# Seven block products for eight in two projections of the mixer, and the recurrence's decay as an exponential

**Trace summary.** The page is one execution under the profiler, slowest core; times in us unless marked ns, Lnnn a source line. Parts: engine busy times, 40 slices in busy tenths (PEclk is TensorE's granted clock), DMA queues, the critical chain, the costliest instruction groups (busy, mean ns, idle before and its releaser), DMA issues.

```text
span 2345.5 us, 54675 instructions
## 1 busy us (share of the span) xinstructions
PE 2320.3 (99%) x23796; PEld 2026.3 (86%) x23796; DVE 1538.3 (66%) x3133; ACT 548.4 (23%) x1280; POOL 413.3 (18%) x483
## 2 busy tenths in 40 slices
PE   8999999999999999999999999999999999999999
PEld 8999888899999998888999988568888889556558
DVE  7886775388778767662897786446666665147652
ACT  2101030111011010301110201235555554032341
POOL 1111000011111110001122520034444441100000
PEclk9999999999999999999999999999999999999999
DMA  7555454445555554545455322013333334212212
GB/s 280 195 181 196 167 194 150 159 177 181 198 180 183 184 200 153 214 145 178 167 193 181 131 86 82 27 36 59 58 59 60 59 58 100 97 54 90 72 36 72
DMA packets 169454, 310.22 MB, mean 132 GB/s; under 512 B 108992, under 2 KB 134768, under 8 KB 135296
## 3 DMA queue, kind: packets, MB, share of 16 engines
q1 hardware_dynamic: 165024, 278.02, 36.6%
q0 software_dynamic: 4192, 28.72, 3.4%
HBM read 293.06 MB, written 13.63 MB: 131 GB/s over the span
## 4 chain that ended last, share of the span: by engine, by line
PE 94%; DVE 3%; ACT 1%; issue 1%; DMA 1%; SPq 0%; POOL 0%; DVEq 0%; ACTq 0%; POOLq 0%
PE psum L704 28%; PE psum L1080 21%; PE psum L1141 12%; PE psum L1249 6%; PE psum L722 6%; PE psum L1352 4%; PE psum L1341 3%; PE psum L1354 2%; PE psum L1328 1%; PE psum L1443 1%; PE psum L1051 1%; DVE arena L2806 1%; PE psum L1369 1%; PE psum L1604 1%; PE psum L1439 1%
## 5 line engine op out<-in xcount | busy, mean ns | idle before, releaser
L704 PE MATMUL psum<-arena,ring 128*128 128x256 f32 (+1 forms) x2864 | 675.4, 395 | 8.4 <-DMA ring<-in_weights 8.1
L704 PEld LDWEIGHTS psum<-arena,ring 128*128 128x128 f32 x2864 | 541.9, 190 | 129.8 <-issue 56.5
L1080 PE MATMUL psum<-arena 128*128 128x128 f32 x2560 | 325.0, 275 | 0.0
L1080 PEld LDWEIGHTS psum<-arena 128*128 128x128 f32 x2560 | 305.1, 192 | 0.0
L1080 PE MATMUL psum<-arena,ring 128*128 128x128 f32 x1920 | 253.6, 275 | 0.0
L1080 PEld LDWEIGHTS psum<-arena,ring 128*128 128x128 f32 x1920 | 233.9, 192 | 0.2
L2365 DVE TENSOR_TENSOR arena<-ring 128x1024 f32<-128x1024 f32 x136 | 171.0, 1257 | 38.8 <-PE psum L1141 34.8
L1141 PE MATMUL psum<-arena 128*128 128x128 f32 x1408 | 184.7, 275 | 0.0
L1141 PEld LDWEIGHTS psum<-arena 128*128 128x128 f32 x1408 | 170.7, 192 | 0.0
L2387 DVE SCALAR_TENSOR_TENSOR arena<-arena 128x256 f32<-128x256 f32 x336 | 164.1, 529 | 5.1
L1352 PE MATMUL psum<-arena 64*64 64x64 f32 x2560 | 159.1, 223 | 5.0 <-DVE arena L2806 3.1
(11 more groups left out here) (338 smaller groups left out, 3322.1 us busy)
## 6 DMA issues: line engine op xcount, KB each, us to landing
ring<-in_weights SPq DMA_DIRECT2D x238, 1024.0 KB, 4.9
arena<-in_ada POOLq DMA_DIRECT2D x24, 1024.0 KB, 5.3
squares<-arena SPq DMA_DIRECT2D x128, 96.0 KB, 2.1
arena<-squares SPq DMA_DIRECT2D x128, 64.0 KB, 2.6
arena<-squares SPq DMA_DIRECT2D x128, 32.0 KB, 2.6
arena<-in_const POOLq DMA_DIRECT2D x1, 1312.0 KB, 6.3
arena<-in_x SPq DMA_DIRECT2D x1, 1024.0 KB, 4.8
ring<-in_weights SPq DMA_DIRECT2D x2, 512.0 KB, 6.7
```

The source lines that it names most:

```text
L704: mm = self.nc.tensor.matmul(out, self.ring[:, slot % RING, i * P:(i + 1) * P], rhs, start=(kc == 0), stop=(kc == len(moving) - 1))
L1080: mm = nc.tensor.matmul(bank[:, n * P:(n + 1) * P], left[:, kind, pair, :], right[:, pair, :], start=(n == 0 and pair == 0), stop=(n == la ...
```

**Old kernel.**

- median of 3 runs: 2345.51 us (2344.74 to 2345.62)
- profiled execution, its own time: 2347.53 us
- its span: 2345.5 us
- PE busy: 2320.3 us (99%)
- DVE busy: 1538.3 us (66%)
- ACT busy: 548.4 us (23%)
- POOL busy: 413.3 us (18%)
- chain that ended last: PE 94%, DVE 3%, ACT 1%, issue 1%, DMA 1%
- granted TensorE clock: 0.998

**Task.**

```python
def rg_lru(u, w_a, b_a, w_x, b_x, lam):
    """h_t = a_t h_{t-1} + sqrt(1-a_t^2) (i_t x_t), a_t = sigmoid(lam)^(c r_t)."""
    ...
    log_a = -LRU_C * r.astype(jnp.float32) * jax.nn.softplus(-lam.astype(jnp.float32))
    a = jnp.exp(log_a)
    mult = jnp.sqrt(-jnp.expm1(2.0 * log_a))
    bx = mult * (i * u).astype(jnp.float32)
    _, h = lax.associative_scan(_lru_combine, (a, bx), axis=1)
    return h.astype(u.dtype)

def hybrid_mixer(...):
    proj = h @ w_in
    ...
    y_pool = pool_mixer(u_pool, pool_w, pool_b, pool_scale) @ w_pool_up
    v = causal_depthwise_conv(u_lru, conv_w, conv_b)
    y_lru = (rg_lru(v, ...) * jax.nn.gelu(u_gelu)) @ w_lru_up
    g = jax.nn.sigmoid(g_logits)
    g_pool, g_lru = g[..., :D_MODEL], g[..., D_MODEL:]
    return (g_pool * y_pool + g_lru * y_lru) @ w_out

for l in range(DEPTH):
    x = x + 0.5 * swiglu_ffn(rmsnorm(x, norm_ffn1[l]), ffn1_w_up[l], ffn1_w_down[l])
    x = x + hybrid_mixer(rmsnorm(x, norm_mix[l]), ...)
    x = x + 0.5 * swiglu_ffn(rmsnorm(x, norm_ffn2[l]), ffn2_w_up[l], ffn2_w_down[l])
```

**Modification.** The weights of the recurrent up product and of the output projection are laid out in quadruples, the unused half slot (`MIXER_PAD`) moves ahead of them, and TensorE takes both as seven products of 128 columns for what were four of 256 (eight of 128). VectorE sums nine slots of weights a layer into three buffers that lie on the gates' space, forms the sums of hs at once and those of y unit by unit, and combines the products; ScalarE copies the first product of each unit of the up product out of PSUM. In the output projection the last pair of unit 0 is placed behind that unit's other pairs. The decay, which VectorE got from tanh with an addition, a reciprocal and a multiply-add, becomes one exponential on ScalarE; for that the root's factor is written as (1 + decay) * root.

```diff
-def down_plan():
+def quad_plan(slots, pairs_of_unit):
 
 
     plan = []
-    for i in range(DOWN_SLOTS):
+    for i in range(slots):
         units = {}
         for place in range(QUADS):
-            unit, pair = divmod(i * QUADS + place, DOWN_PAIRS)
+            unit, pair = divmod(i * QUADS + place, pairs_of_unit)
             units.setdefault(unit, []).append((place, pair))
         plan.append(list(units.items()))
     return plan
 
 
-DOWN_PLAN = down_plan()
+DOWN_PLAN = quad_plan(DOWN_SLOTS, DOWN_PAIRS)
+
+MIXER_UNITS, LRU_PAIRS, OUT_PAIRS = DC // 2, LH // 2, DC // 2
+LRU_PLAN = quad_plan(MIXER_UNITS * LRU_PAIRS // QUADS, LRU_PAIRS)
+OUT_PLAN = quad_plan(MIXER_UNITS * OUT_PAIRS // QUADS, OUT_PAIRS)
+MIXER_SUMS = len(LRU_PLAN) + len(OUT_PLAN)
...
+        for m in range(DC):
+            o.add((lay, "pool_up", m), "dve")
+        for name in ("lru_up", "w_out"):
+            for unit in range(MIXER_UNITS):
+                o.add((lay, name, unit, "first"), "dve")
+                o.add((lay, name, unit, "second"), "dve")
...
+    v_at = mixer.at
...
+    on_gates = Arena(arena, v_at)
+    hs_forms = on_gates.take(3, LRU_PAIRS, P)
+    on_gates = Arena(arena, v_at + LH * T)
+    mixer_sums = [on_gates.take(4, QUADS, P) for _ in range(SUM_BUFFERS)]
+    y_forms = on_gates.take(3, OUT_PAIRS, P)
+    assert on_gates.at <= v_at + 4 * LH * T
+    hs_of = hs.rearrange("p (n k) (s t) -> p n k s t", k=2, s=2)
+    y_of = y.rearrange("p (n k) (s t) -> p n k s t", k=2, s=2)
...
+                def quad_products(name, plan, n_pairs, halves_, forms_, before):
+
+                    out_ = {}
+                    for i, units in enumerate(plan):
+                        slot, at = divmod(st.k, SLOT_TILES)
+                        assert at == 0
+                        pe.wait_ge(s.mixer_sums_ready, before + i + 1)
+                        w = ring[:, slot % RING, :].rearrange("p (w q c) -> p w q c", w=4, q=QUADS)
+                        sum_ = mixer_sums[(before + i) % SUM_BUFFERS]
+                        first = ((w, W11, halves_[:, :, 0, 0, :]), (sum_, S2, forms_[:, 1]), (sum_, S3, halves_[:, :, 0, 1, :]))
+                        second = ((w, W12, halves_[:, :, 1, 0, :]), (sum_, S4, halves_[:, :, 1, 1, :]), (w, W22, forms_[:, 2]),
+                                  (sum_, S1, forms_[:, 0]))
+                        for unit, pairs in units:
+
+                            late = unit == 0 and pairs[-1][1] == n_pairs - 1
+                            for part in (pairs[:-1], pairs[-1:]) if late else (pairs,):
+                                for bank, products in (("first", first), ("second", second)):
+                                    if part and part[0][1] == 0:
+                                        out_[unit, bank] = st.bank((lay, name, unit, bank), len(products) * P)
+                                    for n, (left, kind, right) in enumerate(products):
+                                        for place, pair in part:
+                                            if name == "w_out" and unit == 0 and bank == "first" and n == 0:
+                                                pe.wait_ge(s.y_forms_ready, lay * OUT_PAIRS + pair + 1)
+                                            mm = nc.tensor.matmul(out_[unit, bank][:, n * P:(n + 1) * P], left[:, kind, place, :],
+                                                                  right[:, pair, :], start=(n == 0 and pair == 0),
+                                                                  stop=(n == len(products) - 1 and pair == n_pairs - 1))
+                                            if st.to_release:
+                                                mm.then_inc(s.slot_used, st.to_release)
+                                                st.to_release = 0
+                                    if part and part[-1][1] == n_pairs - 1:
+                                        mm.then_inc(s.bank_full, 1)
+                        st.k += SLOT_TILES
+                        st.to_release += 1
 
                 feed_forward("ffn1", 0)
                 base = (lay * NRES + 1) * DC
@@ -1179,13 +1239,10 @@
                     if m == 0:
                         pe.wait_ge(s.dve_taken, FIRST.taken((lay, "pool_mix", PG - 1)))
                     st.product((lay, "pool_up", m), [pool_out[:, g, :] for g in range(PG)])
-                for m in range(DC):
-                    st.product((lay, "lru_up", m), [hs[:, h, :] for h in range(LH)],
-                               ready=(s.lru_out_written, lay * LH) if m == 0 else None)
-                for m in range(DC):
-                    st.product((lay, "w_out", m), [y[:, kc, :] for kc in range(DC)],
-                               ready=(s.y_written, lay * DC) if m == 0 else None)
                 st.skip(MIXER_PAD)
+                pe.wait_ge(s.hs_forms_ready, lay + 1)
+                quad_products("lru_up", LRU_PLAN, LRU_PAIRS, hs_of, hs_forms, lay * MIXER_SUMS)
+                quad_products("w_out", OUT_PLAN, OUT_PAIRS, y_of, y_forms, lay * MIXER_SUMS + len(LRU_PLAN))
                 feed_forward("ffn2", 2)
...
-                            act.wait_ge(s.dve_taken, FIRST.taken((lay, "w_out", m)))
+                            act.wait_ge(s.x_mixed, lay * DC + m + 1)
...
                 for h in range(LH):
-
                     act.wait_ge(s.act_taken, FIRST.taken((lay, "gate_x", h)))
+                    nc.scalar.activation(hs[:, h, :], t_half[:, h, :], ACT.Exp,
+                                         scale=log_a[:, lay * LH + h:lay * LH + h + 1]).then_inc(s.lru_decay_done, 1)
+                for h in range(LH):
+
                     nc.scalar.activation(t_half[:, h, :], t_half[:, h, :], ACT.Tanh,
                                          scale=lam[:, lay * LH + h:lay * LH + h + 1]).then_inc(s.lru_tanh_done, 1)
                 for h in range(LH):
@@ -1819,6 +1879,13 @@
                 for m in range(2 * DC):
                     act.wait_ge(s.dve_taken, FIRST.taken((lay, "g_logit", m)))
                     nc.scalar.activation(gl[:, m, :], gl[:, m, :], ACT.Sigmoid).then_inc(s.g_done, 1)
+                for unit in range(MIXER_UNITS):
+                    name = lay, "lru_up", unit, "first"
+                    act.wait_ge(s.bank_full, FIRST.full(name))
+                    if unit >= 2:
+                        act.wait_ge(s.lru_p1_added, lay * MIXER_UNITS + unit - 1)
+                    nc.scalar.activation(u_pad[:, unit % 2, PAD:PAD + P], psum[:, FIRST.bank(name), 0:P],
+                                         ACT.Copy).then_inc(s.lru_p1_copied, 1)
...
+                link(ts(log_a, acc, -LRU_C, None, ALU.mult))
...
-
-                    first, second = ((lay, ffn, "down", unit, bank) for bank in ("first", "second"))
+                    sum_slot(slot, slot - SUM_BUFFERS if i >= SUM_BUFFERS else None, weight_sums[n % SUM_BUFFERS],
+                             s.sums_ready)
+
+                def sum_mixer_weights(j):
+
+                    slot = (lay * FIRST_TILES + 3 * FC * DC + MIXER_TILES + MIXER_PAD) // SLOT_TILES - MIXER_SUMS + j
+                    sum_slot(slot, slot - SUM_BUFFERS if j >= SUM_BUFFERS else None,
+                             mixer_sums[(lay * MIXER_SUMS + j) % SUM_BUFFERS], s.mixer_sums_ready)
+
+                def add_down(unit, updated, *name):
+
+                    first, second = ((lay, *name, unit, bank) for bank in ("first", "second"))
                     x1, x2 = x[:, 2 * unit, :], x[:, 2 * unit + 1, :]
                     dve.wait_ge(s.bank_full, FIRST.full(first))
...
                 def recurrence(h):
-                    t = t_half[:, h, :]
                     dve.wait_ge(s.lru_root_done, lay * LH + h + 1)
-                    link(ts(scr[:, 0, :], t, 1.0, None, ALU.add))
-                    link(nc.vector.reciprocal(scr[:, 1, :], scr[:, 0, :]))
-                    ts(scr[:, 2, :], scr[:, 1, :], 2.0, -1.0, ALU.mult, ALU.add)
-                    link(tt(scr[:, 3, :], i_gate[:, h, :], v[:, h, :], ALU.mult))
-
-                    link(stt(scr[:, 1, :], root[:, h, :], 2.0, scr[:, 1, :], ALU.mult, ALU.mult))
+                    dve.wait_ge(s.lru_decay_done, lay * LH + h + 1)
+                    decay = hs[:, h, :]
+                    tt(scr[:, 3, :], i_gate[:, h, :], v[:, h, :], ALU.mult)
+
+                    link(stt(scr[:, 1, :], decay, 1.0, root[:, h, :], ALU.add, ALU.mult))
                     link(tt(scr[:, 1, :], scr[:, 1, :], scr[:, 3, :], ALU.mult))
-                    link(nc.vector.tensor_tensor_scan(hs[:, h, :], scr[:, 2, :], scr[:, 1, :], 0.0, ALU.mult, ALU.add))
+                    link(nc.vector.tensor_tensor_scan(scr[:, 2, :], decay, scr[:, 1, :], 0.0, ALU.mult, ALU.add))
                     dve.wait_ge(s.gelu_done, lay * LH + h + 1)
-                    tt(hs[:, h, :], hs[:, h, :], ge[:, h, :], ALU.mult).then_inc(s.lru_out_written, 1)
+                    tt(hs[:, h, :], scr[:, 2, :], ge[:, h, :], ALU.mult).then_inc(s.lru_out_written, 1)
```

(96 more changed lines are left out.)

**Forecast.** TensorE was taken to set the time in the recurrent up product and output projection; 12.2 us saved there less 0.6 us for seams gave 11.6 us, hence 2334.0 us, range 2331.5 to 2338.5.

**After the run.** The kernel needs nearly the same time, 0.49% less.

The changed kernel takes 2333.35 us (median of 5 runs, 2332.53 to 2336.11), the kernel before 2345.51 us (median of 5, 2343.94 to 2347.08): ratio 0.9951, 95% interval 0.9938 to 0.9965, 12.2 us by the medians. The forecast was 2334.0 us.

The account below looks back on a forecast made before the run.

Parts of the forecast that it names:

- Taking both rates from the trace: Both projections: full product 0.433 us, half-width 0.223 us, so seven for four full ones save 0.170 us a quadruple, 12.2 us.
- VectorE off the path: Both projections: VectorE, idle 3.4 of each 4.3 us, has room for nine weight sums a layer and the combining.
- the strongest way to a slower kernel: VectorE, waiting for weight slots, holds TensorE at nine sums and both seams: over 12 us, about 2352 us; slower 0.03.
- The two seams: Wait for the last y forms, and two x blocks arriving together before the second feed-forward: 0.3 us a layer charged.
- the forecast's sum of 11.6 us: Whole kernel: 12.2 us gained by TensorE's products less 0.6 us charged for seams.
- about covers: Output projection: placing the last pair late, with 4.7 us of work, about covers the wait for the last y forms.
- The exponential: Recurrence: VectorE loses the 1.75 us reciprocal and two short operations, about 2.3 us a head; nothing added to the gain.
- ScalarE's ten exponentials delay the first head: Start of the recurrence: some 5 us of delay, but TensorE fills its eight banks ahead and the gate stage should stay fed.

**Why the prediction was right, and where its terms were off.**

**The cause.** The change makes the kernel 12.2 us faster (2345.51 to 2333.35, ratio 0.9951, interval 0.9938 to 0.9965) because TensorE, which set the time all through the recurrent up product and the output projection, takes seven products of 128 columns where it took four of 256. In each layer the stretch of both projections went from 62.4 to 56.3 us, busy without a gap in either kernel. Four products of 256 columns at 0.4333 us (1.733) became seven of 128 at 0.2233 (1.563): 0.170 us for each of 36 quadruples in each of two layers, 12.2 us. With block products in the output projection alone the kernel gained 5.3 us where 32 quadruples at that rate give 5.4.

**Taking both rates from the trace and not from the arithmetic** was the step that mattered. An eighth of the columns would have been 15.6 us. A half-width product costs 0.516 of a full one; splitting each product of the two projections of the kernel before in halves and saving none cost 3.9 us (2350.3 us, ratio 1.0019). That is the toll on 576 half products; the change has 504 of them, a toll of 3.4 us, and 15.6 less 3.4 is the measured gain. The Trainium skill, "FP8 and Floating Point Precision", TensorE Precision Notes, counts four passes for a product in full 32-bit floats, and "TensorE: Matmul & The Clock Gate", Back-to-back issue gap, has N / 2.4 + 2.5 ns for an isolated pass of N columns. An estimate from the two is 4 x (128 / 2.4 + 2.5) = 223.3 ns, as measured, and 436.7 ns for 256 columns, where the trace has 433.3. The same section gives 81 ns for a pass of 128 columns in a stream with weight loads; four of them would be 324 ns, which this trace does not bear out. Whether the columns or the weight load ahead of each product set the narrow rate stays open: the loads were busy all of the 56.3 us stretch after the change, and 54.5 of 62.4 us before it.

**VectorE off the path: right, but with less room than the prediction suggested.** The prediction read idle time of 3.4 in every 4.3 us and said that VectorE had room. It rose from 10.2 to 45.8 us busy in the 56.3 us stretch. No product waited for it, but the last operands of the output projection's first slot were ready only 0.45 us before they were used. What the prediction named as the strongest way to a slower kernel, VectorE waiting for weights at each of nine sums and holding up TensorE, did not come: its longest wait ahead of a sum was 3.3 us, for TensorE and not for weights, and TensorE shows no idle between the g logits and the feed-forward.

**The two seams: charged 0.6 us in all, they cost nothing measurable.** From the first to the last product for a mean square in the first block, which brackets both mixers, the gain is 12.0 us (1095.1 to 1083.1) where the rates give 12.2, within the rounding of the rows; so the forecast's sum of 11.6 us was short by just this charge. The last pair of the output projection's first unit is placed late, behind 4.7 us of work that doesn't need it, and the prediction said that this "about covers" the wait for the last sums of y; it did, with 0.45 us to spare. What it did not see is how much hung on this. With that pair in its plain place the kernel took 2345.09 us, ratio 0.9998 to the kernel before: the gain was gone. TensorE stood idle for 3.5 us a layer, which set it back by 3.6, and behind the idle it ran at half its clock (granted 0.50, the lower of its levels of 1.2 and 2.4 GHz) for 3.4 us in one layer and some 6 in the other, which cost another 1.7 and 3.0 us. The Trainium skill, "TensorE: Matmul & The Clock Gate", What's actually happening, says that throttled is the default and that activity lifts it, with which these stretches agree: the full clock came back only after TensorE had worked again.

**The exponential: forecast as no part of the sum, and it is none.** It took about 2.4 us a head from VectorE (a head without pool mixing 5.22 us before, 2.77 after; 2.3 had been forecast), and VectorE then stood waiting for TensorE, 3 us before each late g logit. With the old decay back under the block products, the piece that brackets both mixers took 1083.0 us against 1083.1, and the kernel 0.9957 of the time before (0.9942 to 0.9972). Even so the first weight sum ended 4.5 us before its use. The prediction let ScalarE's ten exponentials delay the first head by some 5 us. It started 1.8 us after the first g logit's take before and 7.2 us after, 5.5 us later, with 6.25 us of waiting on VectorE; TensorE had banks to fill and shows no idle.

**What is left over.** In the two profiled executions the spans differ by 12.1 us, but not all in the mixers. TensorE's first product starts at 8.1 us in both, yet the first twelve took 0.8 us less in the changed kernel's execution, and about as much was given back in the second block, by two waits of 0.5 and 0.3 us. Such amounts change from one execution to the next and are no effect of the change.

**What to carry to other kernels.**

Where TensorE is busy without a gap and the clock is full, price a block product scheme by the two start-to-start rates of full and narrow products in the kernel's own trace: here seven for eight was worth 10%, not 12.5%. Then look for the one place where the next product needs the last result of the stage before. Work that doesn't need it, set in front, can be worth more than the wait it hides: here it hid a wait of 3.5 us, behind which the clock would have been at half. Shortening the work of an engine whose results are ready ahead of their use, here by 4.5 us even with the longer decay, brings nothing by itself.

**What the runs showed of the hardware.**

An idle of 3.5 us on TensorE, in the kernel with the late pair in its plain place, was followed by 3.4 us in one layer and some 6 us in the other at a granted clock of 0.50; the same idle thus cost 5.3 us and 6.6 us in all. How long the slow part lasts varied between two identical places of one execution.

Such a place is left in the changed kernel, and in the kernel before: one wait of TensorE for ScalarE in the second block.

```profile
PE psum L1661 <- ACT arena L2147: 3.3, 1, 3.3
```

The stretches behind its end at 2064.0, with the granted clock behind POOL's column:

```profile
2064.00:2066.00 2.00, 1.98 (x5) 1.64 (x6) 2.00 (x7) 2.00 (x6) 0.00 (x0) 0.50 0.00 0
2066.00:2068.00 2.00, 2.00 (x7) 1.55 (x6) 1.97 (x2) 0.56 (x2) 0.00 (x0) 0.50 0.00 0
2068.00:2070.00 2.00, 2.00 (x6) 1.64 (x5) 2.00 (x6) 1.79 (x5) 0.00 (x0) 0.50 0.00 0
2070.00:2072.00 2.00, 2.00 (x10) 1.69 (x10) 0.94 (x3) 1.51 (x4) 0.00 (x0) 0.96 0.00 0
```

That is about 6 us at half clock again. No run here takes this wait away. In the changed kernel's trace TensorE's other waits behind its first product are of 0.8 us at most, and the granted clock is 1.00 in every stretch of 20 us that holds only these. With the old decay back, one of them lasted 1.1 us, and the clock fell to 0.50 behind it.

ScalarE loaded a table of 1.28 us ahead of the exponentials and none between them and the tanh that follows:

```profile
318.00 1.28 ACT L1870 ACT_TABLE_LOAD   x1
319.29 4.10 ACT L1870 ACTIVATE arena<-arena 128x256 f32<-128x256 f32 x10
323.29 4.08 ACT L1874 ACTIVATE arena<-arena 128x256 f32<-128x256 f32 x10
```

The Trainium skill, "ScalarE: Activation LUTs", Table sets: the hidden batching unit, puts exponential and tanh in one set, which the trace agrees with: the exponentials (L1870) cost 4.0 us and one load a layer, and the tanh (L1874) needed none behind them.
